# A decoder trunk on one core: the mixers' first projections split into three one-pass products

**Profile.** The page is one execution under the profiler, slowest core; times in us unless marked ns, Lnnn a source line. Parts: engine busy times, 40 slices in busy tenths (PEclk is TensorE's granted clock), DMA queues, the critical chain, the costliest instruction groups (busy, mean ns, idle before and its releaser), DMA issues.

```text
span 1302.2 us, 15655 instructions
## 1 busy us (share of the span) xinstructions
PE 1275.3 (98%) x6043; PEld 1022.5 (79%) x6043; DVE 965.1 (74%) x1090; ACT 819.7 (63%) x1195; POOL 31.5 (2%) x21
## 2 busy tenths in 40 slices
PE   8999999999999999999999999999999999999996
PEld 6867568888888675788888888888888888888885
DVE  2476364455424764898899989989899899889897
ACT  2125354444411353687888888888888878878885
POOL 0000000000000000010000000000000000000300
PEclk9999999999999999999999999999999999999999
DMA  8206286441520261899999999999999999999981
GB/s 339 114 1 244 94 342 239 185 180 64 216 106 29 93 246 38 359 397 390 376 367 387 385 381 364 390 383 366 399 373 370 393 379 356 389 370 362 413 365 46
DMA packets 35647, 367.58 MB, mean 282 GB/s; under 512 B 4080, under 2 KB 4208, under 8 KB 8048
## 3 DMA queue, kind: packets, MB, share of 16 engines
q1 hardware_dynamic: 32832, 356.56, 69.4%
q0 software_dynamic: 1440, 5.24, 1.0%
q10 hardware_dynamic: 1296, 4.72, 0.9%
HBM read 360.73 MB, written 5.77 MB: 281 GB/s over the span
## 4 chain that ended last, share of the span: by engine, by line
PE 92%; DVE 4%; ACT 2%; issue 1%; DMA 1%; SPq 0%; ACTq 0%; DVEq 0%
PE ps L613 88%; PE ps L616 4%; DVE wlU L1733 1%; DMA ring<-mix_in 1%; ACT arena L1187 1%; DVE arena L1572 0%; DVE wlD L1740 0%; ACT L1234 0%; DVE xn L1975 0%; ACT whU L1279 0%; DVE hTl L1854 0%; DVE arena L1586 0%; DVE x L1704 0%; DVE arena L1669 0%; ACT xn L1125 0%
## 5 line engine op out<-in xcount | busy, mean ns | idle before, releaser
L1733 DVE TENSOR_TENSOR wlU<-ring,whU 128x2048 fp32r<-128x2048 f32 x198 | 453.5, 2291 | 64.3 <-ACT whU L1279 59.6
L1279 ACT ACTIVATE whU<-ring 128x1024 fp32r<-128x1024 f32 x396 | 417.7, 1061 | 60.7 <-PE ps L613 53.2
L613 PE MATMUL ps<-whU,hTh 128*128 128x512 f32 x880 | 352.9, 401 | 1.7 <-DVE wlU L1733 1.7
L613 PE MATMUL ps<-whU,hTl 128*128 128x512 f32 x880 | 345.0, 392 | 0.0
L613 PE MATMUL ps<-wlU,hTh 128*128 128x512 f32 x880 | 343.0, 390 | 0.0
L1740 DVE TENSOR_TENSOR wlD<-ring,whD 128x2048 fp32r<-128x2048 f32 x97 | 222.3, 2291 | 39.2 <-ACT whD L1291 39.0
L1291 ACT ACTIVATE whD<-ring 128x1024 fp32r<-128x1024 f32 x194 | 205.1, 1065 | 59.2 <-PE ps L613 52.8
L613 PEld LDWEIGHTS ps<-whU,hTl 128*128 128x128 f32 x880 | 165.1, 188 | 36.1
L613 PEld LDWEIGHTS ps<-whU,hTh 128*128 128x128 f32 x880 | 165.3, 188 | 33.9 <-DVE wlU L1733 2.5
L613 PEld LDWEIGHTS ps<-wlU,hTh 128*128 128x128 f32 x880 | 166.0, 189 | 32.4
L613 PE MATMUL ps<-whD,gTh 128*128 128x512 f32 x428 | 168.7, 394 | 0.5 <-DVE gTl L1758 0.4
(11 more groups left out here) (217 smaller groups left out, 940.4 us busy)
## 6 DMA issues: line engine op xcount, KB each, us to landing
ring<-moe_in SPq DMA_DIRECT2D x88, 2048.0 KB, 8.4
ring<-moe_in SPq DMA_DIRECT2D x88, 1024.0 KB, 8.6
ring<-ffn_in SPq DMA_DIRECT2D x11, 2048.0 KB, 8.4
ring<-mix_in SPq DMA_DIRECT2D x6, 3072.0 KB, 10.8
ring<-ffn_in SPq DMA_DIRECT2D x11, 1024.0 KB, 6.3
ring<-mix_in SPq DMA_DIRECT2D x4, 2048.0 KB, 13.2
ring<-mix_in SPq DMA_DIRECT2D x2, 2176.0 KB, 8.4
ring<-mix_in SPq DMA_DIRECT2D x2, 2112.0 KB, 13.8
```

The source lines that it names most:

```text
L613: return nc.tensor.matmul(o, lhsT, rhs, start=first, stop=last, skip_group_check=True)
L1279: A(whU[:, p, :], ring[:, f.slot(J), p * PIECE:(p + 1) * PIECE], ACT.Copy).then_inc(s_hi, 1)
L1733: V.tensor_tensor(wlU[:, w, :], raw, whU[:, w, :].bitcast(F32), ALU.subtract).then_inc(s_lo, 1)
```

**Timings so far.**

| what | value |
|---|---|
| median of three runs | 1304.18 us |
| span of the profiled execution | 1302.2 us |
| TensorE matmul busy | 1275.3 us, 98% |
| VectorE busy | 965.1 us, 74% |
| ScalarE busy | 819.7 us, 63% |
| GpSimd busy | 31.5 us, 2% |
| chain of waits, TensorE's share | 92% |
| TensorE, window 11.00 to 109.90 us | busy 97.99 of 98.90 us |
| TensorE, window 109.90 to 133.10 us | busy 20.06 of 23.20 us |

**Reference program.**

```python
for l in range(DEPTH):
    h = rmsnorm(x, ln_attn[l])
    x = x + token_mixer(h, w_in[l], ...)
    h = rmsnorm(x, ln_ffn[l])
    x = x + (swiglu(h, ...) if l % 2 == 0 else moe_ffn(h, ...))
...
def token_mixer(h, w_in, ...):
    proj = h @ w_in
    (q, k_c, v_c, k_s, v_s, k_w, v_w, gl, conv_in, rq, rk, rv, rg) = jnp.split(proj, offs, axis=-1)
    o_a = nsa_mixer(q, k_c, v_c, k_s, v_s, k_w, v_w, gl, ...)
    o_b = conformer_conv(conv_in, ...)
    o_c = retention(rq, rk, rv, rg, ret_gn)
    return jnp.concatenate([o_a, o_b, o_c], axis=-1) @ w_out
```

**Modification.** Eight groups of 256 columns of the projection (SPLITS: the retention's k and q, the convolution's two halves, q in two parts, ks with the window keys, and kc with vc) go over to three one-pass products. ScalarE copies the high part of the input (stage split) and of each weight piece (stage piece, into one of four places, HOMES); VectorE subtracts to make the input's remainder; GpSimd subtracts to make the weights' remainder, in place in the ring. vsw and rvg stay in float32. The order of stages changes: the pieces are put in, score 1 goes ahead of kcv 1, the convolution's parts lie otherwise, and convB, hidT, rsilu, rroot, retnorm and retcat are moved among the softmax units.

```diff
-HEAD = [("stat", 0), ("nT", 0), ("stat", 1), ("vsw", 0), ("nT", 1), ("rqk", 0), ("vsw", 1), ("rqk", 1),
-        ("cg", 0), ("ca", 0)] + conv(0, 1) + [("q", 0), ("retT", 0)] + conv(1, 4) + [("q", 1), ("retT", 1)] + conv(4, 7) + \
-       [("ks", 0)] + conv(7, 9) + [("kcv", 0), ("score", 0), ("kcv", 1)] + conv(9, 11) + [("score", 1)] + conv(11, 12)
+HEAD = [("stat", 0), ("nT", 0), ("stat", 1), ("split", 0), ("vsw", 0), ("nT", 1), ("piece", 0), ("split", 1),
+        ("piece", 1), ("rqk", 0), ("vsw", 1), ("piece", 2), ("rqk", 1), ("piece", 3), ("cg", 0), ("ca", 0), ("piece", 4)] + \
+       conv(0, 1) + [("piece", 5), ("q", 0), ("retT", 0)] + conv(1, 3) + [("piece", 6), ("q", 1), ("retT", 1)] + conv(3, 5) + \
+       [("piece", 7), ("ks", 0)] + conv(5, 9) + [("kcv", 0), ("score", 0), ("score", 1), ("kcv", 1)] + conv(9, 12)
+
+AHEAD = {6: [("convB", 0), ("hidT", 0), ("hidT", 1), ("rsilu", 0)], 8: [("retcat", 0)]}
 
 BESIDE = {0: [("rvg", 0)] + conv(12, 14), 1: [("rvg", 1)] + conv(14, 16), 2: [("rets", 0), ("rets", 1)],
-          3: [("reto", 0), ("convT", 0)], 4: [("hid", 0), ("cnorm", 0), ("croot", 0)], 5: [("hid", 1), ("cnorm", 1), ("retnorm", 0), ("rroot", 0)],
-          6: [("convB", 0), ("hidT", 0), ("hidT", 1), ("rsilu", 0), ("retnorm", 1)], 7: [("cmpkv", 0), ("conv_pw", 0)],
-          8: [("retcat", 0), ("cscore", 0), ("out", 0)], 9: [("out", 1)],
+          3: [("reto", 0), ("convT", 0)], 4: [("hid", 0), ("cnorm", 0), ("croot", 0)], 5: [("hid", 1), ("cnorm", 1), ("retnorm", 0)],
+          6: [], 7: [("rroot", 0), ("cmpkv", 0), ("conv_pw", 0), ("retnorm", 1)],
+          8: [("cscore", 0), ("out", 0)], 9: [("out", 1)],
...
-                for z in [("probT", k)] + [("score", k + 2)] * (k + 2 < len(UNITS)) + BESIDE[k] + [("pv", k)]] + TAIL
+                for z in [("probT", k)] + AHEAD.get(k, []) + [("score", k + 2)] * (k + 2 < len(UNITS)) + BESIDE[k] + [("pv", k)]] + TAIL
...
+SPLITS = ((VW, 536, 280, "rqk", 1), (RET, 768, 0, "rqk", 1), (CONV, 768, 512, "cg", 0), (CONV, 768, 256, "ca", 0),
+          (QK, 768, 0, "q", 0), (QK, 768, 256, "q", 1), (QK, 768, 512, "ks", 0), (CONV, 768, 0, "kcv", 0))
+RQK_K, RQK_Q, CG, CA, Q0, Q1, KS, KCV = range(8)
+HOMES = 4
...
+            def split_ready(l, n):
+
+                pe.wait_ge(s_mlo, len(SPLITS) * l + n + 1)
+
+            def width_major(o, l, n, half):
 
-                w = weights(l, m, 768)
+                w = slice(half * P, (half + 1) * P)
+                low = piece_of(ringl, l, n)
                 for k in range(KD):
-                    last = mm(o, w[:, k, col:col + P], hT[:, k, :], k == 0, k == KD - 1)
+                    last = three(o, whM[n % HOMES][:, k, w], low[:, k, w], hTh[:, k, :], hTl[:, k, :], k == 0, k == KD - 1)
+                return last
...
                     elif stage == "rqk":
                         o = begin(l, stage, k)
-                        token_major(o[:, 256:512], l, VW, 536, k, 280, 256)
-                        if k == 0:
-                            landed(l, RET)
-                        is_full(token_major(o[:, 0:256], l, RET, 768, k, 0, 256), l, stage, k)
+                        pe.wait_ge(s_mhTl, NT * l + k + 1)
+                        split_ready(l, RQK_K)
+                        split_major(o[:, 256:512], l, RQK_K, k)
+                        split_ready(l, RQK_Q)
+                        is_full(split_major(o[:, 0:256], l, RQK_Q, k), l, stage, k)
...
+                    elif stage == "piece":
+                        m, width, col, reader, at = SPLITS[k]
+                        n = mix_load(l, m)
+                        act.wait_ge(slot_full[n % SLOTS], filled(n))
+                        if l == 0 and m == VW:
+                            act.wait_ge(s_half, 16)
+                        if k >= HOMES:
+                            full(act, l, SPLITS[k - HOMES][3], SPLITS[k - HOMES][4])
+                        elif k == 1:
+                            full(act, l, "nT", NT - 1, 1)
+                        A(whM[k % HOMES][:], piece_of(ring, l, k), ACT.Copy).then_inc(s_mhi, 1)
...
+                    elif stage == "split":
+                        dve.wait_ge(s_mhT, NT * l + k + 1)
+                        t = slice(k * P, (k + 1) * P)
+                        for half in range(2):
+                            c = slice(4 * half, 4 * half + 4)
+                            last = V.tensor_tensor(hTl[:, c, t], hT[:, c, t], hTh[:, c, t].bitcast(F32), ALU.subtract)
+                        last.then_inc(s_mhTl, 1)
...
+                for n in range(len(SPLITS)):
+                    pool.wait_ge(s_mhi, len(SPLITS) * l + n + 1)
+                    G.tensor_tensor(piece_of(ringl, l, n), piece_of(ring, l, n), whM[n % HOMES][:].bitcast(F32),
+                                    ALU.subtract).then_inc(s_mlo, 1)
```

More of the change, by code:

```diff
@@ L253, in hybrid_trunk_kernel @@
         ps = ctx.enter_context(nc.psum_tensor("ps", [P, BANKS, 512], F32))
+        cst = sb("cst", [P, CONST_COLS])
+        ring_at = nc.sbuf_base
         ring = sb("ring", [P, SLOTS, SLOT])
-        cst = sb("cst", [P, CONST_COLS])
+        ringl = nc.alloc_sbuf_tensor_at("ringl", [P, SLOTS, SLOT], F32R, offset=ring_at)
         par = sb("par", [P, DEPTH, PARAM_COLS])
@@ L267, in hybrid_trunk_kernel @@
         arena = sb("arena", [P, ARENA])
+        mix_at = {}
         def arena_of(start, end):
@@ L274, in view @@
                 n = int(np.prod(shape[1:]))
+                mix_at[name] = at[0]
                 v = arena[:, at[0]:at[0] + n]
@@ L295, in hybrid_trunk_kernel @@
         mix = arena_of(EARLY_WORDS, ARENA)
+        catT = mix("catT", [P, KD, T])
         gates = mix("gates", [P, NT, HEADS, 3])
@@ L318, in hybrid_trunk_kernel @@
         rst = mix("rst", [P, 5, NT, RET_HEADS])
-        catT = mix("catT", [P, KD, T])
         cacc = mix("cacc", [P, 2, NC, T])
@@ L375, in hybrid_trunk_kernel @@
         xl = nc.alloc_sbuf_tensor_at("xl", [P, NT, D], F32R, offset=xn_at)
+        home_at = (arena_at + 4 * 6144, xn_at, arena_at + 4 * mix_at["catT"], arena_at + 4 * (-(-mix_at["cln"] // 8) * 8))
+        whM = [nc.alloc_sbuf_tensor_at(f"whM{h}", [P, KD, FC], F32R, offset=home_at[h]) for h in range(HOMES)]
         beforeb = sb("beforeb", [P, P], BF16)
@@ L449, in hybrid_trunk_kernel @@
         s_warm = sem("s_warm")
+        s_mhT = sem("s_mhT")
+        s_mhTl = sem("s_mhTl")
+        s_mhi = sem("s_mhi")
+        s_mlo = sem("s_mlo")
         s_gather = sem("s_gather")
@@ L504, in item, with piece_of @@
             return ring[:, mix_load(l, m) % SLOTS, :]
+        def piece_of(buf, l, n):
+            m, width, col = SPLITS[n][:3]
+            w = buf[:, mix_load(l, m) % SLOTS, 0:KD * width].rearrange("p (k n) -> p k n", k=KD)
+            return w[:, :, col:col + FC]
         def half_of(i, h):
@@ L630, in weights, with split_major @@
                 return item(l, m)[:, 0:KD * width].rearrange("p (k n) -> p k n", k=KD)
-            def width_major(o, l, m, col):
-                w = weights(l, m, 768)
-                for k in range(KD):
-                    last = mm(o, w[:, k, col:col + P], hT[:, k, :], k == 0, k == KD - 1)
+            def split_ready(l, n):
[3 more added lines that the diff above has]
+                low = piece_of(ringl, l, n)
+                for k in range(KD):
+                    last = three(o, whM[n % HOMES][:, k, w], low[:, k, w], hTh[:, k, :], hTl[:, k, :], k == 0, k == KD - 1)
+                return last
+            def split_major(o, l, n, i):
+                low = piece_of(ringl, l, n)
+                t = slice(i * P, (i + 1) * P)
+                for k in range(KD):
+                    last = three(o, hTh[:, k, t], hTl[:, k, t], whM[n % HOMES][:, k, :], low[:, k, :], k == 0, k == KD - 1)
                 return last
@@ L687, in mixer @@
                         o = begin(l, stage, k)
-                        if k == 0:
-                            landed(l, QK)
-                        width_major(o[:, 0:T], l, QK, 2 * k * P)
-                        is_full(width_major(o[:, T:2 * T], l, QK, (2 * k + 1) * P), l, stage, k)
+                        split_ready(l, Q0 + k)
+                        width_major(o[:, 0:T], l, Q0 + k, 0)
+                        is_full(width_major(o[:, T:2 * T], l, Q0 + k, 1), l, stage, k)
                     elif stage == "ks":
                         o = begin(l, stage)
-                        width_major(o[:, 0:T], l, QK, 4 * P)
-                        is_full(width_major(o[:, T:2 * T], l, QK, 5 * P), l, stage)
+                        split_ready(l, KS)
+                        width_major(o[:, 0:T], l, KS, 0)
+                        is_full(width_major(o[:, T:2 * T], l, KS, 1), l, stage)
                     elif stage == "kcv":
@@ L698, in mixer @@
                             begin(l, stage)
-                        last = width_major(bank(l, stage)[:, k * T:(k + 1) * T], l, CONV, k * P)
+                            split_ready(l, KCV)
```

(14 more changed lines are left out.)

**Effect.** Change in run time: +1.4%.

The changed kernel took 1323.43 us, the median of four runs, beside 1304.22 us for the kernel before on the same chip: 19.2 us slower, ratio 1.0145 with a 95% interval of 1.0128 to 1.0163.

What follows compares the result with a forecast made beforehand. TensorE was taken to bound the projections. Some 5 us lost in layer 0, about 1 us gained in layer 1 and perhaps 1 us from moved stages net 3 to 4 us more: 1308 us, range 1297 to 1318.

Steps and rivals of the forecast that it cites:

- the mechanism of the waits: Ahead of every split piece: a ScalarE copy, 2.1 us, and GpSimd's subtraction, taken as 4 us; eight are 32 us a layer.
- the saving that stands against the waits: 128 products a layer, each 0.435 us in float32 against 0.33 us for three one-pass: 13.8 us less TensorE work per mixer.
- 5 us lost in layer 0: Layer 0's mixer: late q, pieces 6 and 7 behind retT and convolution taps outweigh 7 us won back; some 5 us lost.
- 1 us gained in layer 1: Layer 1's mixer: the wait for pieces 0 to 2 and the taps eat most of 13.8 us; about 1 us gained.
- rqk 1's end: Layer 0: with piece 1's remainder done at 27.5 us, rqk 1 ends near 39 us instead of 35.
- q's start: Layer 0: after QK's load of 10.8 us, a copy and a subtraction, q starts near 56.5 us instead of 49.2.
- The series ahead of the pieces: Layer 0: ScalarE is free for piece 0 only at 17.4 us; its remainder is done at 23.5, piece 1's at 27.5.
- in layer 1 the weights are there: Layer 1's mixer: weights already present, leaving about 10 us of waiting for pieces 0 to 2 and the convolution's taps.
- the wait for the first pieces: Layer 1's mixer: TensorE waits about 10 us for pieces 0 to 2.
- The moved stages: Stages moved among the softmax units: may save 1 us altogether.
- The convolution's taps between ks and score 0: Both layers: eight taps, 0.46 us an operation and two each, now stand ahead of score 0, counted as a loss.
- The other side: Strongest case for faster: GpSimd needs only 2.5 us a piece and moved stages close softmax waits, 1292 us; faster 0.27.

**Why the prediction was half right.**

It said 1308 us, some 4 us slower; the kernel took 1323.4 us, 19.2 us slower. The sign was right, and so was the mechanism of the waits (a copy and a remainder ahead of every product). The step that failed is the saving that stands against the waits, 13.8 us in each mixer: it came to 6.1 us.

**The main cause.** A split product cannot start before ScalarE has copied its weight piece and GpSimd has made the remainder, and the change makes the pieces just in time. TensorE waits 13.8 us in layer 0 and 13.4 us in layer 1 for GpSimd's subtraction, and saves only 6.1 us of work in each. With GpSimd's work left out and all of TensorE's products kept, the kernel took 1294.8 us, 28.6 us less than the change and 8.7 us less than the kernel before. With GpSimd writing zeros in place of the subtraction for some 4.3 us a piece (4.65 in the change) and reading nothing it took 1321.9 us, so it is the time to the remainder and not a stall of VectorE that costs. In the traces, the two mixers take 25.9 us less without GpSimd's work: 19.0 us of TensorE's idle time (what is left of the waits at the pieces' signals, 4.9 and 2.5 us, is for the copies and loads), and 6.9 us of its busy time, for the same number of products at a higher clock.

**The step that failed: what one-pass products save.** The prediction took 27.6 us of TensorE's work off the two mixers; its busy time fell by 12.2 us. The 15.4 us between them are as much as the whole miss. The waits came out near their forecast: 5 us lost in layer 0 and 1 us gained in layer 1, each with 13.8 us saved, stand for 18.8 and 12.8 us of added idle time, 31.6 us together; measured were 14.2 and 14.8 us, 29.0 together. That the sums agree so well is in part luck, since one mixer was put too high and the other too low.

The saving failed in two ways. The first was a wrong reading: 13.8 us a mixer came from 0.109 us a product, and that row was of the router's products of eight columns. At the full clock, 48 products took 5.65 us, 0.118 us each; 128 times (0.435 less three times 0.118) is 10.5 us a mixer. The two mixers together were overstated by 6.6 us. With GpSimd's work left out, TensorE's busy time was 10.8 us (layer 0) and 8.3 us (layer 1) below the kernel before.

**The clock was not in the sum.** This is the second way. Busy time fell by 6.1 us a mixer, not 10.5. The missing 4.4 us go with TensorE's clock: of the 8.8 us of both mixers, 6.9 come back when GpSimd's work is left out, and with them the clock. In the changed kernel it was low behind the long waits. Behind a wait of 6.2 us the granted clock was 0.50 for 5.5 us, and 48 products took 7.76 us behind a wait of 4.7 us. In layer 1 it was 0.80 from 415.1 to 422.4 us, behind a wait of 3.8 us, and 0.84 from 447.7 to 458.7 us, behind one of 3.4 us in the scores; behind a wait of 1.5 us in layer 0 it was 1.00 (41.2 to 54.2 us). Windows of the changed kernel (columns: stretch, length, busy time of TensorE, weight loads, VectorE, ScalarE, GpSimd, granted clock, DMA share, GB/s):

```profile
23.30:28.80 5.50, 5.46 (x25) 5.49 (x26) 5.42 (x2) 0.00 (x0) 4.88 (x1) 0.50 0.93 402
28.80:31.50 2.70, 2.70 (x24) 2.70 (x24) 0.00 (x0) 0.00 (x0) 0.00 (x0) 0.99 0.03 6
...
58.90:66.60 7.70, 7.70 (x50) 7.70 (x51) 7.56 (x8) 0.00 (x0) 4.41 (x1) 0.73 0.00 0
```

At 0.50, which is 1.2 of 2.4 GHz, 25 products fill 5.5 us; right behind, at 0.99, 24 fill 2.7 us.

The routing's 1.8 us are another matter. From the mixer's last addition to the first repeated weight copy of the experts it took 20.3 us before and 22.1 us after; from 538.6 to 547.4 us the clock was 0.63, where the same stages of the kernel before had 0.82. But it took 21.9 us in the trace of the kernel before with only the order of stages changed, and 20.2 us with zeros written in place of the remainders, where TensorE waits for pieces too. So they are not shown to be the split's; why the clock falls further in some of these traces no run shows.

**Layer 0: right in kind, too small.** The prediction put rqk 1's end (the last product of the retention's q and k) at 39 us and q's start at 56.5 us, against 35.2 and 49.2 before; measured were 41.2 and 58.9. The series ahead of the pieces was sized well: the first remainder was done at 23.2 us (forecast 23.5), and load, copy and remainder between rqk 1 and q took 17.6 us (forecast 17.5), though GpSimd's piece was estimated at 4 us and takes 4.65 on average. What came late were the products: 25 of them took 5.5 us at half the clock, and the 48 behind QK's load took 7.76 us instead of 5.65. The mixer lost 8.1 us where 5 us were forecast.

**Layer 1: a second step that failed.** The prediction held that "in layer 1 the weights are there" and gave that mixer a gain of 1 us; it lost 8.8. QK, the weights of q and ks, is not there: its load takes the ring slot of VW, which the products of rqk still read, so it starts at 398.39 us, when rqk 1 ends, in layer 1 as in layer 0. It lands at 408.5, and copy and remainder let q start at 415.17, behind a wait of 3.8 us. Before, the same load was issued at 384.21 us and hidden behind 14 us of cg and ca, the convolution's products; faster products in front of it uncover it. With QK's three groups back in float32 the kernel took 1315.1 us, 8.3 us less than the change, although 96 of its 256 split products were float32 again. Yet of the some 10 us by which this mixer was missed, only 2.0 are idle time (14.8 us added, 12.8 forecast): the wait for the first pieces was 8.2 us where about 10 were forecast. The other 7.7 are the saving, 6.1 us for 13.8.

**The moved stages.** They were credited with 1 us. Alone on the kernel before they gave 1303.97 us against 1303.52: nothing measurable. The convolution's taps between ks and score 0, counted as a loss in both layers, are in that run as well, so whatever they cost there is made up elsewhere in the order. What the order costs or gives together with the split no run shows.

**The other side.** 1292 us was named for a GpSimd of 2.5 us a piece. With no time on GpSimd at all it was 1294.8 us, so that was too low: QK's load and ScalarE's copy stay on the path whatever GpSimd takes.

**What to carry to other kernels.**

Splitting an operand saves time where its parts can be made ahead; where a product waits for them, every step between landing and use (copy, remainder, slot) joins the path. A long wait can be paid a second time in TensorE's clock behind it: here 6.9 us of busy time beside 19.0 us of idle time. Before making products faster, look at what they hide: here 14 us of cg and ca hid a load of 10 us in a ring slot that frees late, and a slot's last reader matters as much as its size. Name the operation before a row's duration goes into a sum: 32 records of 0.109 us were products of another width.

**What the runs showed of the hardware.**

VectorE's operations with both inputs in SBUF stand still while GpSimd subtracts. GpSimd's and VectorE's timelines in the changed kernel:

```profile
18.69 9.49 POOL L2089 TENSOR_TENSOR ringl<-ring,whM 128x2048 fp32r<-128x2048 f32 x2 [14.83 <-ACT whM L1210]
37.88 9.13 POOL L2089 TENSOR_TENSOR ringl<-ring,whM 128x2048 fp32r<-128x2048 f32 x2 [9.70 <-ACT whM L1210]
54.24 9.07 POOL L2089 TENSOR_TENSOR ringl<-ring,whM 128x2048 fp32r<-128x2048 f32 x2 [7.23 <-ACT whM L1210]
```

```profile
19.61 9.12 DVE L1599 TENSOR_TENSOR hTl<-hT,hTh 128x512 fp32r<-128x512 f32 x2 [1.05 <-ACT hTh L1198]
...
41.26 0.69 DVE L1663 TENSOR_TENSOR arena<-ps,cst 128x512 f32<-128x512 f32 x1 [7.42 <-PE ps L640]
...
42.65 4.91 DVE L1667 TENSOR_TENSOR arena<-arena 128x512 f32<-128x512 f32 x1
...
55.00 8.46 DVE L1569 TENSOR_SCALAR arena<-hc,par 128x256 f32<-128x256 f32 x2
```

Two subtractions that take 1.29 us elsewhere took 9.12 us and ended 0.55 us behind GpSimd's two pieces (28.73 and 28.18 us); an addition of 0.69 us took 4.91 and ended 0.55 us behind the next two (47.56 and 47.01 us); two TENSOR_SCALARs, 0.74 us in the kernel before, took 8.46. An operation that reads one input from PSUM (ps, at 41.26 us) took its usual 0.69 us beside them. With memsets on GpSimd the subtractions and the addition were at 1.29 and 0.69 us again, but the two TENSOR_SCALARs still took 3.40 us. The Trainium skill, SBUF — State Buffer, section "Who interferes with whom", states that a VectorE instruction with two SBUF inputs contends with a GpSimd instruction that reads SBUF and not with one that only writes it, and that tensor_scalar can contend in its two-port mode; both traces agree. Here it cost next to nothing (1323.4 us with the subtractions, 1321.9 us with memsets that were also somewhat shorter): with the memsets VectorE was through with the first convolution parts at 63.8 us, and then stood idle for 14.08 us until TensorE had the next keys.
